# A two-layer encoder trunk on one core: the MLP's down projection by Strassen's seven products

## The chip, the cores and the metric

One core of a Trainium2 chip runs the whole kernel in one launch. The metric is the device time of that launch in microseconds (us), as the median of several runs. Engines are called by their names in the profile: PE (TensorE, matmuls), DVE (VectorE), ACT (ScalarE), POOL (GpSimd), SP (SyncE, which here only issues transfers).

## The reference

The input is 512 tokens of width 1024 in float32. There are two layers and a final RMSNorm. What matters of a layer:

```python
h = rms_norm(x, norm_mix[l]); proj = h @ w_in[l]
...
x = x + jnp.concatenate([att, sgu], axis=-1) @ w_o[l]
h = rms_norm(x, norm_ffn[l])
x = x + jnp.square(jax.nn.relu(h @ w_up[l])) @ w_down[l]      # w_up 1024x4096, w_down 4096x1024
```

`att` is sliding-window attention and `sgu` a spatial gating unit; together they are called the mixer here. The change concerns the last line.

## The kernel before

**Precision.** Every large product is made of three matmuls in the type fp32r. Each factor is split in a high part (a cast to fp32r) and a low part (the value less its high part), and the three are high x low, high x high and low x high, added in PSUM (`three`, L282 to L291). So each weight tile of 128x1024 is loaded into one of four slots of `raw` (SP, L226), cast into `whi` by ACT (L547), and subtracted into `wlo` by POOL (L277). Slot n % 4 of `whi` and `wlo` is free again when PE has used weight n - 4 (`w_used`); `raw` is free when POOL has subtracted (`wait_low`).

**MLP.** The 4096 hidden columns are handled in four quarters of 1024. A quarter has 8 up tiles: `up` makes 128 hidden columns for all 512 tokens, 8 chunks x 3 matmuls of 512 columns, and each tile has a PSUM bank. DVE rectifies the bank into `z` (`rectified`, L990), ACT squares it into `pp` (L733) and casts it into `ahi` (L737), DVE subtracts into `alo` (L995, both inputs in SBUF). The down projection then has two halves of 512 output columns. `halves` goes over 4 weight tiles, 4 token tiles and 2 chunks with three matmuls each (L286 to L288); DVE adds the four banks of a half into the residual `xt` (`add`, L971). In the last quarter of a layer the second half is made tile by tile (`tiles`), so that the norm of the first token tiles (`squares` L558, `normed` L766, `turn` L315, `turned_high` L568, `turned_low` L773) goes on beside PE. The first three up tiles of a layer are made in an early and a late half of the tokens, so that the first ones need not wait for the last token tile's norm.

**Order of work.** Nothing is planned by a program. Each engine has one queue, in the order in which its block of the code is written, and waits on counting semaphores stand in it. ACT casts weight n + 4 before the square of up tile n, in the same queue. POOL does only the low parts, in the order of the weights. DVE does rectifications, low parts of the hidden tiles and the additions. Before all this PE runs ten matmuls on a tile of ones (L457), which DVE fills at L782.

Of the kernel before, what the change touches and what calls it, by code (L numbers as in the profile page):

```python
# [11 lines left out]
P = 128  # L12
DEPTH = 2
# [17 lines left out]

GV_POS, K_POS, Q_POS, V_POS, U_POS, WO_POS, MLP_POS = 0, 4, 5, 9, 10, 14, 22
PER_QUARTER = 2 * KC
# [4 lines left out]

MIX_PAIRS = ((4, 5), (6, 0), (1, 2), (3, 7))
PLAIN_PAIRS = ((0, 1), (2, 3), (4, 5), (6, 7))  # L40
# [10 lines left out]
def up_pos(q, m):  # L51
    return MLP_POS + q * PER_QUARTER + m


def down_pos(q, h, g):
    return MLP_POS + q * PER_QUARTER + KC + h * 4 + g
# [6 lines left out]
def added(l, stage, h, t):  # L63

    return l * 8 * (1 + QUARTERS) + stage * 8 + h * 4 + t + 1


def tiled(l, stage, h, t):

    return l * 6 * (1 + QUARTERS) + stage * 6 + h * 3 + t + 1  # L70


def build(nc, x, gains, weights, sinks, ws, bs, alibi, ident_in, out):
    with ExitStack() as ctx:
# [6 lines left out]
        raw = sb("raw", [P, SLOTS, D])  # L81
# [6 lines left out]
        ahi = sb("ahi", [P, KC, SEQ], F32R)  # L88
        alo = sb("alo", [P, KC, SEQ], F32R)
# [5 lines left out]
        kt = sb("kt", [P, CHUNK + SEQ])  # L95
        vt = sb("vt", [P, CHUNK + SEQ])
        qt = sb("qt", [P, NCH, 4, CHUNK])
        vband = sb("vband", [P, NCH, P])
        band = sb("band", [P, 4, NCH, P])
# [7 lines left out]

        ut = sb("ut", [P, 4, SEQ])
        gv = sb("gv", [P, NT, SEQ])
        z = sb("z", [P, 2, SEQ])  # L110
        pp = sb("pp", [P, 2, SEQ])
        sq = sb("sq", [P, 2, SEQ])
# [5 lines left out]

# [3 lines left out]
        ones = sb("ones", [P, SEQ])  # L122
        eps = sb("eps", [P, 2])
        root = sb("root", [P, 1])

        banks = [ctx.enter_context(nc.psum_tensor(f"bank{i}", [P, 512], F32)) for i in range(8)]

        raw_landed = [sem(f"raw_landed{s}") for s in range(SLOTS)]
# [6 lines left out]
        ones_set = sem("ones_set")  # L135
# [49 lines left out]
        hid_ready = sem("hid_ready")  # L185
        hid_hi = sem("hid_hi")
# [13 lines left out]
        def flat(c):  # L200
            return band[:, c, :, :].rearrange("p n k -> p (n k)")

        def xn(t):
            return flat(t % 2)

        def turn_bank(l, t, b):
            return bank(l, 2 * (t % 2) + b)
# [14 lines left out]
        def _(sp):  # L222
            def load(n):
                if n >= SLOTS:
                    wait_low(sp, n - SLOTS)
                sp.dma_start(raw[:, n % SLOTS, :], weights[n]).then_inc(raw_landed[n % SLOTS], 16)  # L226
# [20 lines left out]
            load(0)  # L247
            load_x(2)
            load(1)
            load_x(3)  # L250
            for l in range(DEPTH):
                for pos in range(2 if l == 0 else 0, PER_LAYER):
                    load(nth(l, pos))
# [4 lines left out]
                    if pos == up_pos(1, 0):  # L258
                        load_gain(2 * l + 2)

            for t in range(NT - 1):
                sp.wait_ge(out_ready, t + 1)
                sp.dma_start(out[t], flat(t)).then_inc(out_stored, 16)
            for h in range(2):
                sp.wait_ge(out_ready, NT + h)
                cols = slice(h * 512, (h + 1) * 512)
                sp.dma_start(out[NT - 1][:, cols], flat(NT - 1)[:, cols]).then_inc(out_stored, 16)
# [3 lines left out]
        def _(pool):  # L271
            pool.memset(eps[:, 0:1], EPS)
            pool.memset(eps[:, 1:2], 4 * EPS).then_inc(eps_set, 1)
            for n in range(DEPTH * PER_LAYER):
                if n not in LOW_BY_DVE:
                    pool.wait_ge(whi_ready, n + 1)
                    pool.tensor_tensor(wlo[:, n % SLOTS, :], raw[:, n % SLOTS, :], whi[:, n % SLOTS, :], ALU.subtract) \  # L277
                        .then_inc(low_by_pool, 1)

        @block.tensor  # L280
        def _(pe):
# [21 lines left out]
            def turn(norm, t):  # L303

                l = norm // 2
                pe.wait_ge(xn_ready, norm * NT + t + 1)
                if t >= 2:
                    pe.wait_ge(xlo_ready, norm * 8 + (t - 2) * 2 + 2)
                elif norm % 2:
                    pe.wait_ge(x_added, added(l, 0, 0, 2 * t + 1))  # L310
                elif norm:
                    pe.wait_ge(x_added, added(l - 1, QUARTERS, 0, 2 * t + 1))
                for b in range(2):
                    for c in range(4):
                        mm = pe.transpose(turn_bank(l, t, b)[:, tok(c)], xn(t)[:, tok(4 * b + c)], ident[:, :])  # L315
                    mm.then_inc(turned, 1)

            def gate_values(l, s4, tiles):
                n = nth(l, GV_POS + s4)
                wait_low(pe, n)  # L320
                for t in tiles:
                    if s4 == 0:
                        pe.wait_ge(xlo_ready, 2 * l * 8 + t * 2 + 2)
                        if l:
                            pe.wait_ge(x_added, added(l - 1, QUARTERS, 1, t))
                    for b in range(2):
                        mm = three(bank(l, 4 + t)[:, :], xhi[:, 2 * s4 + b, :], xlo[:, 2 * s4 + b, :], n,
                                   slice(b * 512, (b + 1) * 512), tok(t), s4 == 0 and b == 0, s4 == 3 and b == 1, True)
                    if t == NT - 1:
# [4 lines left out]
            def halves(l, stage, h, pairs, pos, hi, lo, before_chunk=None):  # L334

                for g in range(4):
                    n = nth(l, pos(h, g))
                    wait_low(pe, n)
                    for t in range(NT):
                        for b in range(2):  # L340
                            kc = pairs[g][b]
                            if before_chunk is not None and t == 0:
                                before_chunk(kc)
                            mm = three(bank(l, h_bank(stage, h) + t)[:, :], hi[:, kc, :], lo[:, kc, :], n,
# [5 lines left out]
            def tiles(l, stage, h, pairs, pos, hi, lo, after_tile):  # L350

                for t in range(NT):
                    for g in range(4):
                        n = nth(l, pos(h, g))
                        if t == 0:
                            wait_low(pe, n)
                        for b in range(2):
                            kc = pairs[g][b]
                            mm = three(bank(l, h_bank(stage, h) + t)[:, :], hi[:, kc, :], lo[:, kc, :], n,
# [7 lines left out]
            def h_bank(stage, h):  # L367
                return 4 * h if stage == 0 else 4 - 4 * h
# [9 lines left out]
            def scores(l, tp):  # L378
                pe.wait_ge(taken, l * 6 + 2 * tp + 3)
# [59 lines left out]
            def up(l, q, m, tokens=slice(0, SEQ)):  # L439
                o = bank(l, 4 + m if m < 4 else m - 4)  # L440
                if tokens.start == 0:
                    if q == 0:
                        pe.wait_ge(xlo_ready, (2 * l + 1) * 8 + tokens.stop // P * 2)
                        if m < 4:
                            pe.wait_ge(x_added, added(l, 0, 1, m))
                    else:
                        pe.wait_ge(x_added, added(l, q, m // 4, m % 4))
                elif q == 0:
                    pe.wait_ge(xlo_ready, (2 * l + 1) * 8 + 8)
                return columns(o, nth(l, up_pos(q, m)), xhi, xlo, tokens)  # L450

            def ready_hidden(l, q):
                return lambda kc: pe.wait_ge(hid_lo, l * (QUARTERS * KC) + q * KC + kc + 1)

# [623 lines left out]
```

## Time and profile before

| | us |
|---|---|
| median of 3 runs | 1012.36 |
| lowest and highest | 1010.86, 1012.49 |
| the profiled execution, its own time | 1011.46 |
| its span, first to last instruction | 1009.6 |

The mean granted clock of PE is 0.998 of full speed. The span is what the profile's times add up to; 1.9 us of the execution's own time lie around it. A matmul's duration in the profile is its latency, and neighbours overlap, so the pace is read from the distance of their starts. Idle time of an engine that isn't the bottleneck costs nothing.

### The profile page before, as it was taken

The page shows a single profiled execution, that of the slowest core. Times are in us where ns is not written, and L with a number is a line of the kernel's source. Part 1 is how long each engine was busy: PE and PEld are TensorE (multiplying, and loading weights), DVE is VectorE, ACT ScalarE, POOL GpSimd, SP SyncE. Part 2 cuts the span into 40 slices and gives each one's busy share as a digit, 9 for nine tenths or more (in the row PEclk, how much of TensorE's full clock was granted, in tenths as well). Part 3 has the DMA queues.
Part 4 walks back from the last instruction along what each step waited for, and adds up shares of the span by engine and source line. Part 5 has one row for each costly group of instructions (what it writes and reads, how often), then busy time and mean ns, then how long its engine had stood idle before and what let it go on. Part 6 is the DMA issues. An engine that isn't in the chain of part 4 may idle for free.

```text
span 1009.6 us, 11616 instructions
## 1 busy us (share of the span) xinstructions
PE 997.3 (99%) x4820; PEld 826.8 (82%) x4820; DVE 320.6 (32%) x468; ACT 377.2 (37%) x620; POOL 422.1 (42%) x177
## 2 busy tenths in 40 slices
PE   8999999999999999999999999999999999999997
PEld 5788789888888888888887888898888888888886
DVE  5575434221221222122338752422112212212223
ACT  5556425421431332233255663443124224323322
POOL 2554225444444444344246334254444444443440
PEclk9999999999999999999999999999999999999999
DMA  8332112332222222322134212132323222223212
GB/s 291 106 112 84 63 63 89 120 125 84 105 101 87 105 94 93 105 90 99 63 110 146 84 64 83 44 125 104 124 85 104 98 90 105 90 98 105 86 40 83
DMA packets 28819, 99.64 MB, mean 99 GB/s; under 512 B 4320, under 2 KB 4448, under 8 KB 28768
## 3 DMA queue, kind: packets, MB, share of 16 engines
q1 hardware_dynamic: 28176, 97.79, 28.0%
q10 hardware_dynamic: 592, 1.12, 0.3%
q8 instruction: 38, 0.62, 0.2%
q14 instruction: 13, 0.11, 0.0%
HBM read 96.80 MB, written 2.10 MB: 98 GB/s over the span
## 4 chain that ended last, share of the span: by engine, by line
PE 97%; ACT 1%; POOL 1%; DVE 0%; issue 0%; DVEq 0%; ACTq 0%
PE bank L286 15%; PE bank L289 15%; PE bank L287 15%; PE bank L288 15%; PE bank L290 15%; PE bank L291 15%; PE bank L315 1%; PE bank L457 1%; PE bank L389 1%; POOL wlo L277 1%; PE bank L424 1%; PE bank L434 1%; PE bank L415 1%; ACT whi L547 0%; ACT L613 0%; ACT pp L613 0%
## 5 line engine op out<-in xcount | busy, mean ns | idle before, releaser
L277 POOL TENSOR_TENSOR wlo<-raw,whi 128x1024 fp32r<-128x1024 f32 x171 | 421.8, 2470 | 562.5 <-ACT whi L547 562.5
L547 ACT ACTIVATE whi<-raw 128x1024 fp32r<-128x1024 f32 x172 | 181.3, 1058 | 495.2 <-PE bank L288 266.4
L289 PE MATMUL bank<-xhi,wlo 128*128 128x512 f32 (+1 forms) x720 | 271.9, 378 | 2.5 <-POOL wlo L277 2.5
L291 PE MATMUL bank<-xlo,whi 128*128 128x512 f32 (+1 forms) x720 | 270.2, 375 | 0.0
L290 PE MATMUL bank<-xhi,whi 128*128 128x512 f32 (+1 forms) x720 | 270.1, 375 | 0.0
L286 PE MATMUL bank<-wlo,ahi 128*128 128x512 f32 x640 | 249.8, 390 | 0.0
L288 PE MATMUL bank<-whi,alo 128*128 128x512 f32 x640 | 249.1, 389 | 0.0
L287 PE MATMUL bank<-whi,ahi 128*128 128x512 f32 x640 | 249.1, 389 | 0.0
L289 PEld LDWEIGHTS bank<-xhi,wlo 128*128 128x128 f32 x720 | 135.6, 188 | 28.0 <-issue 3.7
L291 PEld LDWEIGHTS bank<-xlo,whi 128*128 128x128 f32 x720 | 135.6, 188 | 24.5
L290 PEld LDWEIGHTS bank<-xhi,whi 128*128 128x128 f32 x720 | 135.6, 188 | 23.7
L971 DVE TENSOR_TENSOR xt<-bank,xt 128x512 f32<-128x512 f32 x80 | 55.3, 692 | 313.3 <-PE bank L288 313.3
L286 PEld LDWEIGHTS bank<-wlo,ahi 128*128 128x128 f32 x640 | 120.2, 188 | 25.6 <-issue 0.8
L288 PEld LDWEIGHTS bank<-whi,alo 128*128 128x128 f32 x640 | 120.2, 188 | 24.9
L287 PEld LDWEIGHTS bank<-whi,ahi 128*128 128x128 f32 x640 | 120.2, 188 | 24.6
L990 DVE TENSOR_SCALAR z<-bank 128x512 f32<-128x512 f32 x64 | 44.3, 692 | 264.0 <-PE bank L291 264.0
L995 DVE TENSOR_TENSOR alo<-pp,ahi 128x512 fp32r<-128x512 f32 x64 | 52.8, 825 | 8.3 <-ACT ahi L737 8.3
L737 ACT CAST ahi<-pp 128x512 fp32r<-128x512 f32 x64 | 39.8, 622 | 2.0
L733 ACT ACTIVATE pp<-z 128x512 f32<-128x512 f32 x64 | 39.3, 615 | 0.0
L558 ACT ACTIVATE gv<-xt 128x1024 f32<-128x1024 f32 x20 | 21.3, 1067 | 34.8 <-DVE xt L971 31.9
L568 ACT CAST xhi<-bank 128x512 fp32r<-128x512 f32 x32 | 17.1, 590 | 42.6 <-PE bank L315 42.6
L626 ACT ACTIVATE band<-band,negmax 128x128 f32<-128x128 f32 x64 | 24.8, 388 | 11.6 <-DVE negmax L863 11.6
(80 smaller groups left out, 478.9 us busy)
## 6 DMA issues: line engine op xcount, KB each, us to landing
raw<-weights_in SPq DMA_DIRECT2D x172, 512.0 KB, 3.2
xt<-x_in SPq DMA_DIRECT2D x4, 512.0 KB, 8.2
gbc<-gains_in SPq DMA_DIRECT2D x4, 512.0 KB, 4.2
out_t<-band SPq DMA_DIRECT2D x3, 512.0 KB, 2.6
gbc<-gains_in ACTq DMA_DIRECT2D x1, 512.0 KB, 6.7
bias<-alibi_in ACTq DMA_DIRECT2D x1, 512.0 KB, 8.7
wst<-ws_in SPq DMA_DIRECT2D x2, 256.0 KB, 6.1
bsb<-bs_in SPq DMA_DIRECT2D x4, 128.0 KB, 5.9
```

Of the source, the lines that this page charges most:

```text
L277: pool.tensor_tensor(wlo[:, n % SLOTS, :], raw[:, n % SLOTS, :], whi[:, n % SLOTS, :], ALU.subtract) \
L286: pe.matmul(o, hi[:, tokens], wlo[:, s, wc], start=first, stop=False)
L287: pe.matmul(o, hi[:, tokens], whi[:, s, wc], start=False, stop=False)
L288: return pe.matmul(o, lo[:, tokens], whi[:, s, wc], start=False, stop=last)
L289: pe.matmul(o, wlo[:, s, wc], hi[:, tokens], start=first, stop=False)
L290: pe.matmul(o, whi[:, s, wc], hi[:, tokens], start=False, stop=False)
L291: return pe.matmul(o, whi[:, s, wc], lo[:, tokens], start=False, stop=last)
L547: act.activation(whi[:, n % SLOTS, :], raw[:, n % SLOTS, :], ACT.Copy).then_inc(whi_ready, 1)
L737: act.copy(ahi[:, m, :], pp[:, m % 2, :]).then_inc(hid_hi, 1)
L971: dve.tensor_tensor(xt[:, t, cols], bank(l, b + t)[:, :], xt[:, t, cols], ALU.add).then_inc(x_added, 1)
L990: dve.tensor_scalar(z[:, m % 2, :], bank(l, 4 + m if m < 4 else m - 4)[:, :], 0.0, None, ALU.max) \
L995: dve.tensor_tensor(alo[:, m, :], pp[:, m % 2, :], ahi[:, m, :], ALU.subtract).then_inc(hid_lo, 1)
```

## The change

In each quarter the hidden activations, 512 tokens x 1024 hidden columns, are seen as 2x2 blocks A11 to A22 of 256 tokens x 512 columns, and the quarter's down weights as 2x2 blocks B11 to B22 of 512x512. The four output blocks come from seven products instead of eight. Each product has 4 chunks of 128 hidden columns, 2 token tiles and three matmuls of 512 columns, and uses 2 weight tiles of 128x1024.

The left factors are A11, A22 and five sums or differences of blocks. ACT squares into `hid`; of a pair of up tiles (the up tiles come in the order 0, 4, 1, 5, 2, 6, 3, 7) ACT casts A12, A11, A22 as far as they are factors (768 columns), DVE subtracts, makes the five sums, ACT casts the other 1024 columns, DVE subtracts again. The right factors are B11 and B22 as loaded and five sums, made by DVE in the `raw` slots, in place over blocks that are used up. `raw` has ten slots, six of them (`rawx`) in the place of mixer buffers; `fhi`, `flo`, `hid`, `z` lie in that place too. The products' banks are those that the up tiles of the quarter have left.

The order of a quarter's weights is: 8 up tiles, then two each for M3, M4, M2, M1, M6, M5, M7. In the last quarter of a layer M5 and M7 go by token tile, and the norms take the token tiles in the order 2, 3, 0, 1. The output is scaled in `xt` instead of `band`. The core of the diff:

```diff
+M3, M4, M2, M1, M6, M5, M7 = range(7)
+PRODUCTS = ((A11, 0, ((0, 1, 1), (1, 1, 1))), (A22, 1, ((0, 0, 1), (1, 0, 1))), (F2, 2, ((1, 0, 1), (1, 1, -1))),
+            (F1, 0, ((0, 0, 1), (1, 1, 1))), (F6, 1, ((1, 1, 1),)), (F5, 2, ((0, 1, 1), (0, 0, -1))),
+            (F7, 0, ((0, 0, 1),)))
+READ_BEFORE = {M1: M3, M6: M4, M5: M2, M7: M1}
+BLOCK_SLOT = (0, 4, 2, 8)
+PRODUCT_SLOT = (6, 2, 0, 0, 4, 8, 6)
 # PE
+            def product(l, q, r):
+                for j in range(PAIRS):
+                    if j % 2 == 0:
+                        wait_low(pe, nth(l, down_pos(q, r, j // 2)))
+                    if r in (M3, M2):
+                        pe.wait_ge(hid_lo, ((l * QUARTERS + q) * PAIRS + j) * 2 + (2 if r == M2 else 1))
+                    for k in range(2):
+                        if j == 0:
+                            product_banks(l, q, r, k)
+                        mm = product_step(l, q, r, j, k)
...
-                    halves(l, 1 + q, 0, PLAIN_PAIRS, pos, ahi, alo, ready_hidden(l, q))
+                    for r in (M3, M4, M2, M1, M6):
+                        product(l, q, r)
 # ACT
-                    for m in range(KC):
-                        hi(up_pos(q, m) + 4)
-                        hidden_square(q, m)
-                        hidden_high(q, m)
+                    for i in range(KC - 1):
+                        hi(up_pos(q, i) + 4)
+                        hidden_square(q, i)
+                        if i % 2:
+                            hidden_high(q, i // 2)
+                            factors_high(q, i // 2)
+                    hidden_square(q, KC - 1)
+                    hidden_high(q, PAIRS - 1)
+                    hi(up_pos(q, KC - 1) + 4)
+                    factors_high(q, PAIRS - 1)
+                    for r in range(len(PRODUCTS) if q < QUARTERS - 1 else M5):
+                        for g in range(2):
+                            hi(down_pos(q, r, g) + 4)
 # DVE
+                def factors(q, j):
+                    c = (l * QUARTERS + q) * PAIRS + j
+                    dve.wait_ge(hid_hi, 2 * c + 1)
+                    dve.tensor_tensor(flo[:, 0:F1 - A11, j, :], hid[:, A11:F1, :], fhi[:, 0:F1 - A11, j, :],
+                                      ALU.subtract).then_inc(hid_lo, 1)
+                    dve.tensor_tensor(hid[:, F2, :], hid[:, A21, :], hid[:, A22, :], ALU.add)
...
+                    dve.wait_ge(hid_hi, 2 * c + 2)
+                    dve.tensor_tensor(flo[:, F1 - A11:, j, :], hid[:, F1:A21, :], fhi[:, F1 - A11:, j, :],
+                                      ALU.subtract).then_inc(hid_lo, 1)
+                def sum_weights(r, g, a, b, op):
+                    dve.tensor_tensor(raw_at(PRODUCT_SLOT[r] + g), raw_at(a + g), raw_at(b + g), op) \
+                        .then_inc(weights_summed, 1)
+                def sum_w1(q, g):
+                    wait_low(dve, nth(l, down_pos(q, M2, g)))
+                    sum_weights(M1, g, BLOCK_SLOT[B11], BLOCK_SLOT[B22], ALU.add)
...
+                for q in range(QUARTERS):
+                    for j in range(2):
+                        rectified(q, 2 * j)
+                        rectified(q, 2 * j + 1)
+                        factors(q, j)
+                    sum_w3(q, 0)
+                    sum_w3(q, 1)
+                    sum_w4(q, 0)
+                    sum_w4(q, 1)
+                    rectified(q, 4)
+                    rectified(q, 5)
+                    factors(q, 2)
+                    sum_w6(0)
+                    rectified(q, 6)
+                    sum_w6(1)
+                    rectified(q, 7)
+                    factors(q, 3)
+                    add_product(q, M3, 0)
+                    add_product(q, M3, 1)
+                    sum_w1(q, 0)
+                    sum_w1(q, 1)
+                    add_product(q, M4, 0)
...
+                    add_product(q, M2, 1)
+                    sum_w7(q, 0)
+                    sum_w7(q, 1)
+                    add_product(q, M1, 0)
...
-            dve.memset(ones[:, :], 1.0).then_inc(ones_set, 1)
+            dve.memset(pp[:, :, :], 1.0).then_inc(warm_set, 1)
```

`product_step` is `three` for one chunk and token tile; `product_banks` waits until the bank's earlier content has been read (the product named in READ_BEFORE, or the rectification). ACT's cast of a weight that is a sum waits for `weights_summed`. `hidden_square` of an even up tile waits until the pair before has been subtracted. `add_product` adds or subtracts a bank of 128x512 into one or two blocks of `xt`, 24 operations a quarter. SP loads the same 172 weight tiles in another order.

## Rows read from the trace of the kernel before

**Rows 1.** The page's part 1: busy us, share of the span, instructions.
```profile
PE 997.3 (99%) x4820; PEld 826.8 (82%) x4820; DVE 320.6 (32%) x468; ACT 377.2 (37%) x620; POOL 422.1 (42%) x177
```
**Rows 2.** PE's waits: waiter, what ended the wait, total us, times, longest.
```profile
PE bank L289 <- POOL wlo L277: 2.5, 2, 1.3
PE bank L457 <- DVE ones L782: 1.4, 1, 1.4
PE bank L286 <- POOL wlo L277: 1.1, 1, 1.1
PE bank L286 <- DVE xlo L773: 0.8, 1, 0.8
```
**Rows 3.** DVE's timeline: the first rectifications of two quarters (start us, duration us).
```profile
340.45 0.69 DVE L990 TENSOR_SCALAR z<-bank 128x512 f32<-128x512 f32 x1 [4.75 <-PE bank L291]
...
427.49 0.69 DVE L990 TENSOR_SCALAR z<-bank 128x512 f32<-128x512 f32 x1 [4.75 <-PE bank L291]
```
**Rows 4.** Windows, up and down stage: busy us of PE, PEld, DVE, ACT, POOL; clock.
```profile
341.50:385.00 43.50, 43.50 (x194) 36.02 (x193) 10.86 (x15) 17.60 (x25) 19.20 (x8) 1.00 0.28 97
385.00:428.50 43.50, 43.50 (x194) 36.02 (x193) 6.23 (x9) 8.46 (x9) 19.19 (x8) 1.00 0.29 97
```
**Rows 5.** POOL's timeline, with the idle time before.
```profile
385.17 2.40 POOL L277 TENSOR_TENSOR wlo<-raw,whi 128x1024 fp32r<-128x1024 f32 x1 [3.04 <-ACT whi L547]
```
**Rows 6.** Timeline after the last up tile of that quarter, without PE.
```profile
378.53 0.69 DVE L990 TENSOR_SCALAR z<-bank 128x512 f32<-128x512 f32 x1 [4.15 <-PE bank L291]
378.59 1.06 ACT L547 ACTIVATE whi<-raw 128x1024 fp32r<-128x1024 f32 x1 [3.21 <-PE bank L291]
...
379.55 0.62 ACT L733 ACTIVATE pp<-z 128x512 f32<-128x512 f32 x1
379.73 2.40 POOL L277 TENSOR_TENSOR wlo<-raw,whi 128x1024 fp32r<-128x1024 f32 x1 [3.04 <-ACT whi L547]
380.20 0.62 ACT L737 CAST ahi<-pp 128x512 fp32r<-128x512 f32 x1
380.85 1.82 DVE L995 TENSOR_TENSOR alo<-pp,ahi 128x512 fp32r<-128x512 f32 x1 [1.04 <-ACT ahi L737]
```
**Rows 7.** Groups by form: busy us, mean ns; for L995 shortest, median, longest ns.
```profile
L547 ACT ACTIVATE whi<-raw 128x1024 fp32r<-128x1024 f32 x172 | 181.3, 1058 | 495.2 <-PE bank L288 266.4 <-PE bank L291 227.7 <-DMA raw<-weights_in 1.1
...
L971 DVE TENSOR_TENSOR xt<-bank,xt 128x512 f32<-128x512 f32 x80 | 55.3, 692 | 313.3 <-PE bank L288 313.3
...
L737 ACT CAST ahi<-pp 128x512 fp32r<-128x512 f32 x64 | 39.8, 622 | 2.0
...
L851 DVE SCALAR_TENSOR_TENSOR band<-bank,bias 128x128 f32<-128x128 f32 x8 | 2.3, 285 | 0.8 <-PE bank L389 0.8
...
L779 DVE TENSOR_TENSOR wlo<-raw,whi 128x1024 fp32r<-128x1024 f32 x1 | 1.2, 1225 | 0.5 <-ACT whi L547 0.5
...
L995 DVE TENSOR_TENSOR alo<-pp,ahi x64: 681/684/1823, 174.9 to 962.1; 128x512 fp32r<-128x512 f32 x64
```
**Rows 8.** Timeline in the mixer: DVE's operation first, POOL's inside it.
```profile
72.30 1.22 DVE L875 TENSOR_TENSOR band<-band,rden 128x1024 f32<-128x1024 f32 x1
72.46 3.32 POOL L277 TENSOR_TENSOR wlo<-raw,whi 128x1024 fp32r<-128x1024 f32 x1 [5.28 <-ACT whi L547]
```
**Rows 9.** Timeline in the mixer: four operations of DVE beside three of POOL.
```profile
53.27 5.21 POOL L277 TENSOR_TENSOR wlo<-raw,whi 128x1024 fp32r<-128x1024 f32 x2 [3.88 <-ACT whi L547]
...
53.72 8.71 DVE L840 TENSOR_TENSOR gv<-gv,grstd 128x512 f32<-128x512 f32 x4
59.37 2.51 POOL L277 TENSOR_TENSOR wlo<-raw,whi 128x1024 fp32r<-128x1024 f32 x1 [0.89 <-ACT whi L547]
```
**Rows 10.** Timeline at the start: the tile of ones and the matmuls on it.
```profile
0.91 0.48 DVE L782 MEMSET ones<- 128x512 f32 x1 [0.91 <-PEq L1070]
...
1.45 10.80 PE L457 MATMUL bank<-ones 128*128 128x512 f32 x20 [1.45 <-DVE ones L782]
```
**Rows 11.** The page's part 6: loads of weights, KB each, median us to landing.
```profile
raw<-weights_in SPq DMA_DIRECT2D x172, 512.0 KB, 3.2
```

More of the change, by code:

```diff
@@ L222, in _, with load, load_mix, load_up @@
         def _(sp):
[L223 to L226, printed above, removed]
+            def load(row, slot):
+                sp.dma_start(raw_at(slot), weights[row]).then_inc(raw_landed[slot], 16)
+            def load_mix(l, pos):
+                if pos >= 4:
+                    wait_low(sp, nth(l, pos - 4))
+                elif l:
+                    sp.wait_ge(weights_summed, summed_weights(l - 1, QUARTERS - 1, M7, pos % 2))
+                    if pos >= 2:
+                        wait_low(sp, nth(l - 1, down_pos(QUARTERS - 1, M1, pos % 2)))
+                load(l * LAYER_ROWS + pos, mix_slot(pos))
+            def load_up(l, q, i):
+                if q == 0 and i < 4:
+                    wait_low(sp, nth(l, MLP_POS - 4 + i))
+                elif q == 0:
+                    sp.wait_ge(w_used, nth(l, wo_pos(1, 3)) + 1)
+                elif i < 4:
+                    sp.wait_ge(weights_summed, summed_weights(l, q - 1, M7, i % 2))
+                    if i < 2:
+                        wait_low(sp, nth(l, down_pos(q - 1, M1, i)))
+                else:
+                    wait_low(sp, nth(l, down_pos(q - 1, M6 if i < 6 else M7, i % 2)))
+                load(l * LAYER_ROWS + MLP_POS + q * QUARTER_ROWS + i, i)
+            def load_block(l, q, b, g):
+                if b != B22:
+                    wait_low(sp, nth(l, up_pos(q, BLOCK_SLOT[b] + g)))
+                elif q == 0:
+                    sp.wait_ge(w_used, nth(l, wo_pos(1, 3)) + 1)
+                else:
+                    wait_low(sp, nth(l, down_pos(q - 1, M5, g)))
+                load(l * LAYER_ROWS + MLP_POS + q * QUARTER_ROWS + KC + 2 * b + g, BLOCK_SLOT[b] + g)
             def load_x(t):
@@ L919, in _ @@
                 variance(2)
-                gate(3, gv[:, 3, :])
+                gate_tile(3)
                 take(K_POS, by_chunk(kt[:, CHUNK:]))
@@ new lines, in _, with rectified @@
+                for t in range(NT):
+                    add(0, t)
+                for t in range(NT):
+                    add(1, t)
+                    if t:
+                        turned_low(2 * l + 1, t - 1)
+                    normed(2 * l + 1, t)
+                turned_low(2 * l + 1, NT - 1)
+                def rectified(q, i):
+                    c = (l * QUARTERS + q) * KC + i
+                    dve.wait_ge(w_used, nth(l, up_pos(q, i)) + 1)
+                    if i >= 2:
+                        dve.wait_ge(hid_ready, c - 1)
+                    dve.tensor_scalar(z[:, i % 2, :], bank(l, up_bank(q, i))[:, :], 0.0, None, ALU.max) \
+                        .then_inc(relu_ready, 1)
```

518 lines of the change are left out of this document (315 added, 203 removed).

## Prediction, made before the changed kernel was run

> **What bounds the kernel now.** I read the page's first part, then PE's own waits, then one quarter of the MLP in windows. PE is busy 99% of the span; POOL, the next, 42% [rows 1]. PE's listed waits come to 5.8 us in 1009.6 [rows 2]: each matmul that is dropped is time won, unless a wait takes its place. One quarter (up and down projection of 1024 hidden columns) runs from the first rectification at 340.45 to the next quarter's at 427.49: 87.04 us for 384 matmuls, 0.2267 us each [rows 3]; 24 of them are 5.44 us, the distance of the rectifications, and 12 are 2.72 us. A matmul's own 389 ns overlaps its neighbours'. In such a quarter DVE is busy 17 us, ACT 26, POOL 38 [rows 4]. These three lie under PE, POOL with 3.04 us idle before each weight [rows 5].
>
> **What the change removes.** The down projection of a quarter goes from 2 halves x 4 weights x 4 tiles x 2 x 3 = 192 matmuls to 7 products x 4 chunks x 2 tiles x 3 = 168, of the same shape. 24 x 0.2267 = 5.44 us, x8 quarters = 43.5 us. PE alone would need 81.6 us a quarter.
>
> **What it adds.** A quarter has 22 weight tiles instead of 16. POOL's subtraction takes 2.40 us [rows 6], so in the products it has 2.40 of each 2.72 us. ACT casts 6 more, 1.06 us each. DVE gets ten sums of 128x1024 (two SBUF inputs; 1.225 us as the like operation at L779), 24 additions of 0.692 into xt instead of 8, and per pair of hidden tiles a subtraction of 768 columns, five sums of 256 and a subtraction of 1024. By the rows of 128, 512 and 1024 columns (0.285, 0.684, 1.225 us) I estimate 0.41 for 256 (the next one issues 0.34 later) and 0.955 for 768; on ACT 0.84 for a cast of 768, between 0.622 and 1.058 [rows 7]. DVE has about 4x4.2 + 10x1.2 + 24x0.69 + 8x0.69 = 51 us in 82. That fits as a sum. It is the order, and one shared resource, that doesn't.
>
> **The resource.** The last L995 of a quarter (both inputs in SBUF) takes 1.82 us instead of 0.684: issued at 380.85, inside POOL's 379.73 to 382.13, it ends 0.54 after POOL [rows 5, 6, 7]. The other way, a 128x1024 DVE operation of 72.30 to 73.52 makes POOL's operation issued at 72.46 last 3.32: it ends 2.40 after 73.38 [rows 8]. L840 shows the turn-taking: four operations of 0.68 on DVE took 8.7 us beside a busy POOL, one for each POOL operation [rows 9]. So an SBUF+SBUF operation on DVE blocked by POOL ends (own time - 0.13) after POOL's end, and POOL's runs 2.40 from 0.13 before DVE's end. Operations with one input in PSUM (L971's additions into xt, L990's rectification) stay at 0.69, though POOL works through much of both stages [rows 3, 7].
>
> The Trainium skill, "SBUF — State Buffer", section "Who interferes with whom", has it as a rule: a DVE instruction with two SBUF inputs and a GpSimd one that reads SBUF exclude each other, the second waiting out the first in full. The trace agrees but for the 0.13 us of overlap; by the page's strict form the forecast would be under 1 us a quarter later.
>
> **One quarter by hand**, in us from its start. Up tile i ends at 5.44(i+1), so the products would begin at 43.5. After a tile's end E, rows 5 and 6 give a pattern [rows 5, 6]: DVE rectifies until E+0.69, ACT casts the next weight from E+0.06 to E+1.12 and squares until E+1.64, POOL subtracts from E+1.20 to E+3.60. The durations are those above; a step that waits for another starts 0.03 after it, and an operation with nothing to wait for issues 0.08 before its predecessor's recorded end.
> - Pair 1 (tiles 2 and 3; E = 21.76): the cast of 768 ends at E+2.52; its subtraction is blocked by POOL and ends at E+3.60+0.82 = E+4.42. Then five sums to E+6.12, ACT's cast of the 1024 to E+7.21, the last subtraction to E+8.47 = 30.2.
> - DVE's queue then has four weight sums ahead of tile 4's rectification. The first releases ACT's cast (31.4 to 32.5) and POOL (32.6); POOL blocks one of the two last: done at 37.0 instead of 34.8.
> - Tile 4, 5 rectified by 38.2 (tile 5's would be due at 32.6). On ACT a weight cast lies ahead of square 5: cast of 768 at 40.7, POOL 39.4 to 41.8 blocks the subtraction: 42.6; sums 44.3, cast 45.4, subtraction 46.6.
> - Sum W6(0) issues at 46.55, just behind POOL's, which blocks it: 50.0. Tile 6: 50.6; W6(1) 51.75; tile 7 rectified at 52.4 (its PE work ended at 43.5). Square 53.0, cast 53.9, subtraction 54.9.
> - The first product M3 can do three of its four chunks (18 x 0.2267 = 4.1 us); the fourth needs that subtraction. Due at 47.4 to 47.6, there at 54.9: **PE waits 7.3 us**.
> - M3 ends 56.25, M4 61.7. M2's first weight: ACT's cast stands behind the cast of the last factors (POOL delays one of their sums by 2.4): 60.8, POOL to 63.4. Wait 1.7.
> - M1's weight is a sum over M2's raw slot: it waits for POOL on M2's first weight (63.4), is blocked by the second (65.8), done 66.9; W1(1) 68.05 in front of POOL, which ends 70.5; M2 ended 68.8. Wait 1.7.
> - From there POOL goes at 2.40 a weight, the two W7 sums taking 0.95 each out of it: M6 waits 0.3 and 0.6. M6 ends 82.3, M5 87.8, M7 93.2.
> So 93.2 us instead of 87.0: 11.6 of waits against 5.44 won, +6.2 x8 = +49.3.
>
> **The edges.** In a layer's last quarter M7 runs inside M5's tiles, so its weights are needed 2.7 earlier, behind the same POOL queue (86.8, 89.2): M7's second pass ends 96.0, +2.8 x2 = 5.6. The first quarter's tiles 0 to 2 come in halves (w_used of tile 1 at 14.5 instead of 10.9): its DVE chain is 1.4 later, x2 = 2.8. At layer 0's end the turns start one tile pair later, and DVE stands in turned_low behind them: 1.5. At the start the memset of pp is twice L782's 0.485, ahead of the warm-up that ends last at 12.25: 0.5 [rows 10]. POOL's and ACT's own queues gain no other step. SP: the same 172 loads of 3.2 us [rows 11]; the latest slot in a quarter (B12, after POOL on up tile 5) is filled at about 18, wanted at 30: nothing. If it failed, DVE's first weight sum, and so tile 4, would be late. Buffers sharing a place: up tiles 4 to 7 load after the output projection; tile 4 is wanted over 12 us later: nothing. READ_BEFORE's waits: M3's additions end 63.5 for M1 at 70.5; the others have more. The last tile's tail is as before.
>
> Sum on the profiled execution: 1011.46 + 49.3 + 5.6 + 2.8 + 1.5 + 0.5 = 1071.2. The median is 0.9 above that execution, so **1071**.
>
> **Bounds.** The least that the rows allow for the lock is that blocked operations overlap well and the later waits are absorbed: then only M3's 7.3 stays. The most is all blocked 256 sums taking turns with POOL: four more turns of 2.4 less the idle of POOL there, 2 a quarter: 1087. DVE's sums can't cost less than nothing: without any blocking the same chain gives 47.7 at M3, a wait near 0.4.
>
> **Rivals.**
> (a) The later waits vanish, M3's stays: 1011.5 - 43.5 + 58.4 + 3.3 = 1030. For it: they are small differences of long chains. 12%.
> (b) It ends faster: POOL and DVE hardly meet, since the weight sums, subtractions and casts depend on each other and may fall into POOL's idle time; the chain reaches M3's fourth chunk at 47.7, just in time. 1011.5 - 43.5 + 4 + 0.5 = 972. It decides in its favour once the waits of a quarter are under 5.44. For it: POOL is idle 3.04 of each 5.44 in the up stage, and the shared resource is held 22x2.40 + 10x0.95 + 4x2.3 = 72 us of 82. Against: three of the four meetings above are forced by the order in which ACT issues; rows 5 and 6 show one in every quarter. 16%, all that lies under 1010 included.
> (c) PE's clock falls in the 7.3 us wait. It was granted 1.00 in every stretch here, but PE never stood over 1.3 us [rows 2, 4]. At the lower level, 1.2 GHz, a matmul would be spaced 0.453 (an estimate: twice 0.2267). Over M3's last 6 and M4's 24 that is +6.8, of which M2's and M1's waits take 3.4: +3.4 x8, 1098. If only half of them are slow, the waits take all of it: the forecast stands. 10%.
> The Trainium skill, "TensorE: Matmul & The Clock Gate", section on the HAM clock gate, says that an idle PE falls to half the clock and has to earn it back; by it (c) or its harmless half happens. No row of this trace shows a fall.
> (d) PE count: that the change doesn't drop 24 matmuls a quarter is excluded by its loops.
>
> **Numbers.** Forecast 62%, own range 1055 to 1087; (a) 12%, (c) 10%, (b) 16%. The range from 1024 to 1100 holds the forecast, (a) and most of (c). A measurement can tell 0.2%, 2 us, from no change. Faster 0.16, same 0.01, slower 0.83.
>
> **What would show it.** PE waiting for DVE's flo once a quarter, about 7 us, and for POOL's wlo 4 to 6 times a quarter, 0.3 to 1.7 each; quarters of 93 us between first rectifications; DVE's sums of weights at over 3 us where POOL runs; PE's busy share near 90%. It is wrong if the flo wait is under 2 us, if blocked sums stay at 1.2, or if PE stays at 98%. A granted clock under 0.97 would be (c).

## The result, and the profile after

The changed kernel takes 1084.34 us (median of 4 runs, 1083.08 to 1085.98) against 1012.0 for the kernel before: ratio 1.0717, 95% interval 1.0697 to 1.0738. Slower by 7.2%, inside the range of 1024 to 1100 and the narrower one of 1055 to 1087, and 13 us above the 1071 that I forecast. Its profiled span is 1084.1 us.

The page of the changed kernel, parts 1 and 2 (busy tenths in 40 slices of the span, PEclk the granted clock):

```profile
PE 992.1 (92%) x4628; PEld 800.4 (74%) x4628; DVE 673.9 (62%) x838; ACT 445.3 (41%) x668; POOL 570.0 (53%) x225
...
PE   8999999789979979997889999996999799799976
...
PEclk9999999989989999998999999998999899899989
```

Against [rows 1], PE has 192 matmuls fewer, as it should, and DVE's busy time has doubled, part of it waiting for POOL. PE's slices show eight dips in the MLP, and the clock's digits dip with seven of them. PE's waits:

```profile
PE bank L437 <- DVE flo L1199: 58.4, 8, 8.3
PE bank L437 <- POOL wlo L428: 19.2, 27, 1.6
PE bank L440 <- POOL wlo L428: 2.5, 2, 1.3
PE bank L462 <- DVE hid L967: 2.1, 2, 1.2
```

The two lines of [rows 2] for POOL have become 29 waits, and at the top stands one wait per quarter, 7.3 us in the mean, for `flo`: the fourth chunk of M3. A quarter's length, from the first rectifications on DVE's timeline, as in [rows 3]:

```profile
264.38 0.69 DVE L1192 TENSOR_SCALAR z<-bank 128x512 f32<-128x512 f32 x1 [4.78 <-PE bank L442]
...
358.31 0.69 DVE L1192 TENSOR_SCALAR z<-bank 128x512 f32<-128x512 f32 x1 [4.76 <-PE bank L442]
```

93.93 us, against 87.04 before. This quarter starts at 258.94 (264.38 - 5.44). The same stretch of the timeline, without PE but for the end of its wait:

```profile
291.54 4.56 DVE L1214 TENSOR_TENSOR raw<-raw 128x1024 f32<-128x1024 f32 x2
291.66 3.35 POOL L428 TENSOR_TENSOR wlo<-rawx,whi 128x1024 fp32r<-128x1024 f32 x1 [7.36 <-ACT whi L735]
296.02 1.27 DVE L1192 TENSOR_SCALAR z<-bank 128x512 f32<-128x512 f32 x2
...
298.39 2.41 POOL L428 TENSOR_TENSOR wlo<-rawx,whi 128x1024 fp32r<-128x1024 f32 x1 [3.38 <-ACT whi L735]
...
299.52 1.83 DVE L1199 TENSOR_TENSOR flo<-hid,fhi 128x512 fp32r<-128x512 f32 x1 [2.22 <-ACT fhi L930]
...
304.36 1.49 DVE L1207 TENSOR_TENSOR flo<-hid,fhi 128x1280 fp32r<-128x1280 f32 x1 [1.33 <-ACT fhi L934]
305.37 2.71 POOL L428 TENSOR_TENSOR wlo<-raw,whi 128x1024 fp32r<-128x1024 f32 x1 [4.56 <-ACT whi L735]
305.77 3.38 DVE L1214 TENSOR_TENSOR rawx<-raw,rawx 128x1024 f32<-128x1024 f32 x1
309.08 0.68 DVE L1192 TENSOR_SCALAR z<-bank 128x512 f32<-128x512 f32 x1
309.68 1.21 DVE L1214 TENSOR_TENSOR rawx<-raw,rawx 128x1024 f32<-128x1024 f32 x1
...
310.81 0.68 DVE L1192 TENSOR_SCALAR z<-bank 128x512 f32<-128x512 f32 x1
...
312.83 0.69 DVE L1199 TENSOR_TENSOR flo<-hid,fhi 128x512 fp32r<-128x512 f32 x1 [1.35 <-ACT fhi L930]
...
313.58 0.79 PE L437 MATMUL bank<-wlo,fhi 128*128 128x512 f32 x1 [6.96 <-DVE flo L1199]
```

Three stretches of DVE are over their own length here, each with a POOL operation around it: a sum W4 (the pair takes 4.56 instead of 2.35), the subtraction of pair 2 (1.83 for 0.69) and W6(0) (3.38 for 1.21). The table puts the hand-made schedule beside the trace, in us from the quarter's start:

| | by hand | trace |
|---|---|---|
| W4 done | 37.0 | 37.2 |
| last subtraction of pair 2 done | 46.6 | 46.9 |
| W6(0) done | 50.0 | 50.2 |
| last tile rectified | 52.4 | 52.6 |
| subtraction for M3's fourth chunk done | 54.9 | 54.6 |
| the quarter's end | 93.2 | 93.9 |

What the forecast gave as an open case is in the windows of that stretch (span; busy PE, PEld, DVE, ACT, POOL; then the granted clock, DMA share and GB/s):

```profile
304.00:308.00 4.00, 2.62 (x12) 1.78 (x10) 3.64 (x2) 1.29 (x2) 2.63 (x1) 1.00 0.00 0
308.00:312.00 4.00, 0.00 (x0) 0.00 (x0) 3.49 (x4) 1.11 (x2) 0.07 (x1) 0.57 0.00 0
312.00:316.00 4.00, 2.42 (x6) 1.94 (x7) 3.17 (x4) 1.73 (x3) 2.17 (x1) 0.50 0.02 4
316.00:320.00 4.00, 4.00 (x14) 3.14 (x13) 2.67 (x4) 2.59 (x3) 0.72 (x2) 0.65 0.01 2
320.00:324.00 4.00, 4.00 (x19) 3.22 (x18) 4.00 (x6) 0.58 (x1) 4.00 (x2) 1.00 0.00 0
```

During PE's wait the clock goes from 1.00 to 0.50, which is 1.2 GHz, and it is back at 1.00 about 5 us after PE starts again at 313.58: by 0.65 in the window from 316, at about 318.8. At half the pace that is some 2.6 us of work lost. The matmuls there start 0.427 us apart, 12 steps in a row, where the forecast's rival (c) had 0.453 for 30 or 15 of them.

The difference of the spans, stretch by stretch (from first rectifications, as above):

| stretch | before | after | difference | forecast |
|---|---|---|---|---|
| start to the first quarter | 171.5 | 174.1 | +2.7 | +0.5 |
| first quarter of layer 0, of layer 1 | 81.9, 81.9 | 90.3, 90.2 | +16.6 | +15.2 |
| the four quarters in the middle | 348.2 | 375.8 | +27.6 | +24.6 |
| last quarter of layer 0 and the mixer | 238.1 | 254.9 | +16.8 | +10.5 |
| last quarter to the end | 88.0 | 98.8 | +10.8 | +9.0 |

The differences add up to 74.5 us against a forecast of 59.8; the profiled execution is the longest of the four runs, so this is more than the 13 us between the medians.

### The profile page after: what moved, and what is told of

It is laid out like the page before. It is cut to its first block, busy times and chain, and to the rows that moved or that the text cites. A ratio compares the mean times of both kernels' runs of the same rounds, so it can differ in the third digit from the quotient of the medians.

```text
span 1084.1 us, 11885 instructions
## 1 busy us (share of the span) xinstructions
PE 992.1 (92%) x4628; PEld 800.4 (74%) x4628; DVE 673.9 (62%) x838; ACT 445.3 (41%) x668; POOL 570.0 (53%) x225
## 4 chain that ended last, share of the span: by engine, by line
PE 49%; DVE 25%; ACT 11%; POOL 10%; issue 4%; DVEq 0%; ACTq 0%
POOL wlo L428 10%; PE bank L440 8%; PE bank L442 8%; PE bank L441 8%; PE bank L437 7%; PE bank L439 6%; PE bank L438 6%; DVE raw L1214 6%; DVE rawx L1214 5%; DVE flo L1199 4%; ACT fhi L934 3%; ACT whi L735 3%; DVE hid L1203 2%; DVE xt L1252 2%; ACT fhi L930 2%
## 5 line engine op out<-in xcount | busy, mean ns | idle before, releaser
L428 POOL TENSOR_TENSOR wlo<-raw,whi 128x1024 fp32r<-128x1024 f32 x123 | 312.8, 2561 | 327.7 <-ACT whi L735 327.7
L428 POOL TENSOR_TENSOR wlo<-rawx,whi 128x1024 fp32r<-128x1024 f32 x96 | 257.6, 2702 | 171.6 <-ACT whi L735 171.5
L437 PE MATMUL bank<-wlo,fhi 128*128 128x512 f32 x448 | 188.0, 420 | 75.4 <-DVE flo L1199 58.4
L735 ACT ACTIVATE whi<-raw 128x1024 fp32r<-128x1024 f32 x124 | 129.3, 1055 | 139.4 <-PE bank L439 73.2
L438 PE MATMUL bank<-whi,fhi 128*128 128x512 f32 x448 | 182.3, 407 | 0.0
L439 PE MATMUL bank<-whi,flo 128*128 128x512 f32 x448 | 181.7, 406 | 0.0
L437 PEld LDWEIGHTS bank<-wlo,fhi 128*128 128x128 f32 x448 | 88.1, 197 | 111.8 <-DVE flo L1199 61.9
L735 ACT ACTIVATE whi<-rawx 128x1024 fp32r<-128x1024 f32 x96 | 100.6, 1056 | 158.6 <-PE bank L442 68.5
L1252 DVE TENSOR_TENSOR xt<-xt,bank 128x512 f32<-128x512 f32 x192 | 120.3, 678 | 62.9 <-PE bank L439 62.4
L439 PEld LDWEIGHTS bank<-whi,flo 128*128 128x128 f32 x448 | 87.8, 196 | 21.2
L438 PEld LDWEIGHTS bank<-whi,fhi 128*128 128x128 f32 x448 | 88.3, 197 | 18.8
```

What stands on the lines that cost most here:

```text
L428: pool.tensor_tensor(wlo[:, n % SLOTS, :], raw_at(source(n)[0]), whi[:, n % SLOTS, :], ALU.subtract) \
L437: pe.matmul(o, hi[:, tokens], wlo[:, s, wc], start=first, stop=False)
L438: pe.matmul(o, hi[:, tokens], whi[:, s, wc], start=False, stop=False)
L439: return pe.matmul(o, lo[:, tokens], whi[:, s, wc], start=False, stop=last)
L735: act.activation(whi[:, n % SLOTS, :], raw_at(slot), ACT.Copy).then_inc(whi_ready, 1)
L1252: dve.tensor_tensor(block, block, bank(l, down_bank(q, r, k))[:, :], ALU.add if sign > 0 else ALU.subtract).then_inc(x_added, 1)
```

## The experiments

All are compared with the kernel before, at 1011 to 1012 us. "Quarter" is the length of the second quarter of layer 0 between first rectifications, where not said otherwise.

**POOL reads nothing.** The low part of every weight is left out; POOL writes zeros instead, for about the same time.

```diff
-                    pool.tensor_tensor(wlo[:, n % SLOTS, :], raw_at(source(n)[0]), whi[:, n % SLOTS, :], ALU.subtract) \
-                        .then_inc(low_by_pool, 1)
+                    for part in range(2):
+                        pool.memset(wlo[:, n % SLOTS, :].bitcast(F32), 0.0).then_inc(part_set, 1)
+                        done += 1
+                        pool.wait_ge(part_set, done)
+                    pool.memset(wlo[:, n % SLOTS, 0:256].bitcast(F32), 0.0).then_inc(low_by_pool, 1)
```

> POOL's subtraction (reads raw and whi) is replaced by three writes of zeros into the same weight tile, 2.25 times its columns, which read nothing; the low part of every weight is left out. The order of all waits stays. Theory A (what DVE's two-input operations and POOL exclude is POOL's reading): no operation of DVE is over its own length, the fourth chunk of M3 waits under 1 us instead of 7.3 per quarter, PE's clock stays at 1.00, and the time is 972 to 985 if POOL's three writes take no more than 2.4 us together. Theory B (the chain of rectification, square, cast, subtraction and sums is too long by itself): the wait stays over 4 us per quarter and the time over 1030. Theory C (POOL's rate is the bound): waits for wlo stay, and the time follows the length of POOL's writes.

Measured: 990.91 us, ratio 0.9794 (0.9777 to 0.9810), granted clock 0.998, quarter 83.2. Its groups by form, and PE's waits:

```profile
L431 POOL MEMSET wlo<- 128x1024 f32 x438 | 419.1, 957 | 474.9 <-ACT whi L740 462.0
...
L434 POOL MEMSET wlo<- 128x256 f32 x219 | 68.4, 312 | 12.6
...
L1204 DVE TENSOR_TENSOR flo<-hid,fhi 128x512 fp32r<-128x512 f32 x32 | 22.1, 692 | 55.2 <-ACT fhi L935 55.2
L1219 DVE TENSOR_TENSOR raw<-raw,rawx 128x1024 f32<-128x1024 f32 x16 | 19.5, 1221 | 5.0 <-POOL wlo L434 5.0
```

```profile
PE bank L442 <- DVE flo L1204: 3.1, 8, 0.6
...
PE bank L442 <- POOL wlo L434: 1.3, 2, 0.7
```

POOL's three writes take 0.957 + 0.957 + 0.312 = 2.23 us, little less than the 2.40 of the subtraction, and DVE's queue, ACT's queue and all waits are those of the changed kernel. Yet the subtraction that had 1.54 us in the mean has 0.69, the sums are back at 1.22, and the fourth chunk waits 0.4 us instead of 7.3. So it is POOL's reading that DVE's operations with two SBUF inputs exclude, and this exclusion is what made the change slower: without it the seven products beat the kernel before by 2%. Theories B and C fall: the writes are 0.17 us shorter than the subtraction, and even if all of that counted at each of the 219 weights it would be 38 us of the 93. The time missed its own range by 6 us. The likely reason is the buffers' place, shown further on, by which I estimate 168 x 0.0057 us in each of eight quarters and 384 x 0.0066 in the output projections, 10 us; no run has POOL's writes with the buffers first.

**DVE's weight sums cut to one column.** The right factors are then unsummed but for that column.

```diff
-                    dve.tensor_tensor(raw_at(PRODUCT_SLOT[r] + g), raw_at(a + g), raw_at(b + g), op)
+                    dve.tensor_tensor(raw_at(PRODUCT_SLOT[r] + g)[:, 0:1], raw_at(a + g)[:, 0:1], raw_at(b + g)[:, 0:1], op)
```

> DVE's ten weight sums per quarter are cut to one column each (the right factors are then wrong but for that column); every wait and the order stay. Theory A: M3's fourth chunk no longer waits (its subtraction ends 2.7 us after the last up tile), the quarter is 82 to 83, the time 972 to 985. Theory B (the factor sums and casts of the hidden tiles are what is late): the wait at M3 stays over 4 us and the time over 1030.

Measured: 1008.55 us, ratio 0.9968 (0.9957 to 0.9980), quarter 84.6. PE's waits:

```profile
PE bank L437 <- POOL wlo L428: 15.4, 12, 1.7
...
PE bank L437 <- DVE flo L1199: 1.7, 2, 0.8
```

Two of the one-column sums on DVE's timeline, the first beside a POOL operation, the second alone:

```profile
204.99 2.36 DVE L1214 TENSOR_TENSOR rawx<-raw,rawx 128x1 f32<-128x1 f32 x1
...
207.87 0.14 DVE L1214 TENSOR_TENSOR rawx<-raw,rawx 128x1 f32<-128x1 f32 x1
```

The wait at M3 is gone but for 1.7 us in the first quarters. The edit doesn't take the meetings away: a sum of one column takes 0.15 us by itself and up to 2.4 where it meets POOL's reading, so the run doesn't separate the sums' length from their meetings with POOL. The time is 24 us above the range that I expected. The quarter's 84.6 us are 3.0 over the 81.6 that PE alone would need: by the distances of its starts PE loses 2.1 us in it at two weights that come late from POOL, and the wider spacing takes 1.0 (168 x 0.0057, by the buffers' place). Cutting the sums gives less than letting them run unblocked: 1008.55 against 990.91 us.

**W6 later.** The two sums go behind the last factors.

```diff
-                    sum_w6(0)
                     rectified(q, 6)
-                    sum_w6(1)
                     rectified(q, 7)
                     factors(q, 3)
+                    sum_w6(0)
+                    sum_w6(1)
```

> The two sums W6 move from between the last rectifications to behind the last factors. Theory A by hand: M3's fourth chunk waits 2.4 us instead of 7.3, M2 2.3 + 0.7 instead of 1.7, M1 5.5 instead of 1.7, since its sums now come later on DVE: the wait moves, a quarter stays within 1 us of 93, time 1070 to 1084, clock above 0.98 because no wait is over 6 us. Rival (M3's wait alone sets the time): the quarter shortens by 4.9, time 1045.

Measured: 1094.1 us, ratio 1.0815 (1.0799 to 1.0831), quarter 95.2 (264.01 to 359.17). PE's waits in that quarter, and its windows:

```profile
PE bank L437 <- POOL wlo L428: 5.5, 3, 5.1
PE bank L437 <- DVE flo L1199: 2.5, 1, 2.5
```

```profile
308.00:312.00 4.00, 3.22 (x9) 2.55 (x10) 3.97 (x5) 0.96 (x1) 2.59 (x1) 0.68 0.02 4
...
324.00:328.00 4.00, 0.11 (x1) 0.00 (x0) 4.00 (x6) 2.28 (x3) 1.22 (x1) 0.81 0.00 0
328.00:332.00 4.00, 2.79 (x7) 2.21 (x8) 4.00 (x7) 1.73 (x2) 4.00 (x3) 0.50 0.01 2
332.00:336.00 4.00, 4.00 (x16) 3.23 (x15) 4.00 (x2) 1.06 (x1) 4.00 (x2) 0.83 0.04 9
```

The wait moved as worked out: 2.5 at M3 (2.4 expected), 5.1 at M1 (5.5 expected). The rival, by which M3's wait alone sets the time, is out. But the time rose, to 10 us above the range that I gave, and the granted clock was 0.96 where I had expected over 0.98. The clock went to 0.50 in M1's wait too, though that was 5.1 us, and it fell even at M3's shorter one of 2.5 us, just after PE had started again at 308.8: 0.68 in the window from 308. Behind M1 no wait is left that could take in the slow stretch. The waits are 8.0 us against 8.1 in the changed kernel, the quarter 1.2 us longer. That the second slow stretch is what makes it longer is read from these rows; no run of this version kept PE busy in its waits.

**PE kept busy in its wait.** 28 matmuls into the bank that M4 overwrites.

```diff
+                    if r == M3 and j == PAIRS - 1:
+                        pe.wait_ge(relu_ready, (l * QUARTERS + q) * KC + 2 * PRODUCTS[M4][1] + 1)
+                        for _ in range(28):
+                            pe.matmul(bank(l, down_bank(q, M4, 0))[:, :], fhi[:, 0, 2, tok(0)],
+                                      whi[:, nth(l, down_pos(q, M3, 1)) % SLOTS, 0:512], start=True, stop=True)
```

> 28 extra matmuls (28 x 0.2267 = 6.3 us) run in PE's wait for M3's fourth chunk, into the bank that M4 overwrites afterwards. Theory A (the clock's fall to half during the wait is mostly absorbed by M2's and M1's later waits): the granted clock goes from 0.97 to 0.99 or 1.00, a quarter shortens from 93.9 to about 93.2, the time from 1084 to 1077 to 1080. Rival (the clock costs what it takes away, some 3.4 us a quarter): 1055 to 1060. If the clock has no part: 1084, unchanged.

Measured: 1084.9 us, ratio 1.0725 (1.0709 to 1.0741), granted clock 0.995, quarter 93.98 (93.93 in the changed kernel). PE's waits:

```profile
PE bank L438 <- POOL wlo L429: 30.9, 31, 1.7
PE bank L438 <- DVE flo L1205: 6.8, 8, 1.9
```

The clock is back and the time isn't; my own expectation of 1077 to 1080 was missed. POOL's waits rose from 19.2 to 30.9 us, 1.5 us a quarter, and in the quarter shown above from 1.1 to 3.1: what the slow stretch took, M2's and M1's waits for POOL give back, as the forecast had it for the mild form of (c). At this place the clock costs nothing. In the version with W6 later, at a place with nothing behind it, it seems to.

**The place of the buffers.** In the changed kernel the products' matmuls are not spaced 0.2267. PE's timeline in M5, three in a row:

```profile
349.19 0.39 PE L437 MATMUL bank<-wlo,fhi 128*128 128x512 f32 x1
349.42 0.40 PE L438 MATMUL bank<-whi,fhi 128*128 128x512 f32 x1
349.65 0.40 PE L439 MATMUL bank<-whi,flo 128*128 128x512 f32 x1
```

Those from 345.5 to 350.5 are 0.2324 apart, those of the output projection from 124 to 134 0.2332, where the kernel before has 0.2267 in its output projection and its down projection. The shape and the loop of the output projection are unchanged, but `ahi`, `alo`, `fhi` and `flo`, which PE loads as weights, now lie behind small buffers. Four kernels change nothing but that place:

```diff
 changed kernel, buffers first
         xlo = sb("xlo", [P, KC, SEQ], F32R)
+        (mixer buffers, fhi, flo, hid, z, rawx declared here)
         gbc = sb("gbc", [P, D])
 changed kernel, 36 bytes or 4 bytes more ahead of them
         root = sb("root", [P, 1])
+        pad = sb("pad", [P, 9])        (or [P, 1])
 kernel before, buffers last
-        ahi = sb("ahi", [P, KC, SEQ], F32R)
-        alo = sb("alo", [P, KC, SEQ], F32R)
...
         root = sb("root", [P, 1])
+        ahi = sb("ahi", [P, KC, SEQ], F32R)
+        alo = sb("alo", [P, KC, SEQ], F32R)
```

> Only the place of the buffers changes: mixer buffers, fhi, flo, hid, z and rawx are declared right behind xlo, as ahi and alo were in the kernel before, ahead of the small buffers (whose sizes are no multiples of 64 bytes). In the changed kernel a matmul of the products is spaced 0.2327 us and one of the output projection 0.2335, against 0.2267 in the kernel before; the up projection kept 0.2267. Theory P (the place of the tile that PE loads as weights costs this): the products go back to 0.2267, 12 matmuls to 2.72, and the time falls by 4 to 10 us, less than the 10.6 us that PE's pace gives by itself, since POOL sets part of the products. Rival (it is the banks or waits of the products): spacing and time stay, 1084.

> The kernel before, with ahi and alo declared behind the small buffers. Theory P: the matmuls that load ahi and alo as weights (1536 of the down projections, 384 of the output projections) go from 0.2267 to about 0.233, and the time rises by 9 to 13 us. Rival: no change within 2 us.

> The changed kernel with one unused buffer of 36 bytes per partition in front of the mixer's and MLP's buffers. Added up, the small buffers before it are 28 bytes over a multiple of 64. Theory P (the start address of the tile loaded as weights counts, by its remainder to 64): spacing in the products 0.2267 and the time near the 1079 of the version with the buffers first. Rival (it is the region of the memory): spacing 0.2327, time 1084.

> The same with a buffer of 4 bytes: the start is then 32 bytes over a multiple of 64. If a multiple of 32 bytes is enough, spacing 0.2267 and 1079; if it has to be 64, spacing near 0.2327 and 1084. I hold the second for likelier, without a row for it.

| kernel | us | ratio (95%) | spacing, output projection | spacing, down projection or products |
|---|---|---|---|---|
| before | 1011.9 | | 0.2267 | 0.2267 |
| before, buffers last | 1023.39 | 1.0111 (1.0095 to 1.0128) | 0.2333 | 0.2323 |
| changed | 1084.34 | 1.0717 (1.0697 to 1.0738) | 0.2332 | 0.2324 |
| changed, buffers first | 1078.91 | 1.0665 (1.0649 to 1.0681) | 0.2267 | 0.2267 |
| changed, 36 bytes more | 1081.61 | 1.0692 (1.0676 to 1.0708) | 0.2289 | 0.2292 |
| changed, 4 bytes more | 1083.90 | 1.0723 (1.0705 to 1.0741) | 0.2333 | 0.2333 |

The output projection is read from 124 to 134, the products from 345.5 to 350.5, the down projection of the two versions of the kernel before from 388 to 400.

The place is worth 11.5 us in the kernel before (by the table 1536 matmuls x 0.0056 and 384 x 0.0066, 11.1), and 5.4 in the changed one, where POOL sets part of the pace. It isn't the products' banks or waits. Which property of the address counts is not settled: 4 bytes more leave time and spacing where they were, and 36 bytes give back only part, so the rule that I had (the remainder to 64 by my sum of the sizes) is at best half right.

**Reordered, and its order alone.** By the theory of the exclusion, a low part costs the shared resource 2.40 us on POOL and about 1 on DVE. With the buffers first, DVE takes the low parts of M4's and M2's weights and one of M6's, ACT casts an up tile's factors ahead of the next weight, and W4, W3, W6 are spread. The second kernel has the same order with all low parts on POOL.

```diff
+LOW_BY_DVE = (0,) + tuple(nth(l, up_pos(q, i)) for l in range(DEPTH) for q in range(QUARTERS) for i in (10, 11, 12, 13, 17))
 # ACT
+                    for j in range(3):
+                        hi(u + 2 * j + 4)
+                        hidden_square(q, 2 * j)
+                        hidden_square(q, 2 * j + 1)
+                        hidden_high(q, j)
+                        factors_high(q, j)
+                        hi(u + 2 * j + 5)
+                    hi(u + 10)
+                    hidden_square(q, 6)
+                    hidden_square(q, 7)
+                    hidden_high(q, 3)
+                    hi(u + 11)
+                    hi(u + 12)
+                    factors_high(q, 3)
 # DVE: rectified 0, 1, factors 0, W4(0), rectified 2, 3, factors 1, W3(0), W3(1), rectified 4, 5, factors 2,
 #      rectified 6, W4(1), rectified 7, low(10), factors 3 with low(11) inside, low(12), low(13), W6, W1,
 #      additions of M3, M4, M2, low(17), W7, the rest as before
```

> A version made by the theory of the changed kernel: same arithmetic, same products, buffers first; five of a quarter's low parts (both weights of M4 and M2, one of M6) go from POOL (2.40 us of the shared resource) to DVE (about 1); ACT casts an up tile's factors ahead of the next weight; the sums W4 and W6 are spread. Theory A: M3's fourth chunk waits under 1 us, other waits of PE about 1 to 2 us a quarter, a quarter 83 to 84.5 us, the time 976 to 992, below both kernels. Theory B (the chain is too long or DVE too full whatever POOL does): waits of over 4 us a quarter stay, the time over 1012.

> The reordered version with all low parts back on POOL: the order of the casts and sums alone. Theory A (what limits the products is the shared resource, held 2.40 us by a low part on POOL and about 1 on DVE): M4's and M2's low parts on POOL block the factor sums, the last subtraction and W6, so M2 and M1 wait 3 to 5 us together; a quarter 86 to 89 us, the time 1020 to 1042. Rival (the order did it): within 5 us of the 1000 of the reordered version.

Measured: 1000.13 us, ratio 0.9885 (0.9871 to 0.9900), quarter 83.3 (252.72 to 336.02), granted clock 0.995; and with all low parts on POOL 1047.98 us, ratio 1.0360 (1.0344 to 1.0375), quarter 89.3. PE's waits, first of the one, then of the other:

```profile
PE bank L437 <- POOL wlo L428: 15.9, 15, 1.6
PE bank L437 <- DVE flo L1203: 4.1, 2, 2.1
```

```profile
PE bank L437 <- POOL wlo L428: 45.3, 21, 3.9
PE bank L437 <- DVE flo L1203: 4.4, 2, 2.2
```

The reordered version beats both kernels, by 1.2% and by 8%; it missed its range of 976 to 992 by 8 us, with its quarter inside the expected 83 to 84.5: the range had no term for the ends of the layers and the seams (the last quarter of layer 0 and the mixer take 243.4 us, 5.3 more than in the kernel before). Order and place alone bring 36 us of the 84 from the changed kernel; moving 5 of 22 low parts from POOL to DVE brings the other 48, though DVE is the busier of the two. This pair alone doesn't tell a shorter queue on POOL from a shared resource held for less time; that the exclusion is at work rests on the run in which POOL reads nothing. The waits are where the theory has them: nearly none in the fourth chunk (only in the first quarters, 2.1 each), and POOL's in the products. The second kernel is 6 us above its range; a wait of 3.9 us at M1 and a clock of 0.981 stand in its profile.

## Why the prediction was right, and where it was off

**What bounds the kernel, and what the change removes.** Right: 24 matmuls a quarter dropped, and most of it would have been time won: with POOL's reading gone the quarter takes 83.2 us against 87.0.

**The shared resource.** Right, and shown. That DVE's subtractions and sums exclude POOL's reading came from one subtraction per quarter and a few operations in the mixer [rows 6, 8, 9]; the run in which POOL only writes shows it by itself. The rule of the Trainium skill ("SBUF — State Buffer", section "Who interferes with whom") also says that a GpSimd instruction which only writes doesn't contend with such a DVE instruction: the trace agrees, with 0.69 us instead of 1.54 for the same subtraction.

**The quarter by hand.** Right to 0.3 us at each step up to M3's wait, although one size in it was wrong. The cast and subtraction of an up pair take 512 columns first (A11 and A22) and 1280 after, not 768 and 1024: I read A12 into the first group. The sum is the same 1792, the early step shorter and the late one longer, so the chain came out alike; that was luck. The description of the change ahead of the prediction has the same slip.

**M2's, M1's and M6's waits.** Off in size: 1.7 + 1.7 + 0.9 = 4.3 forecast, 1.1 in all in the quarter shown, 3.1 there when PE was kept busy. The slow clock (2.6) and the wider spacing (1.0) took their place, and so the quarter's end differs by 0.7 only: the sum was right because one thing stood in for another.

**The clock, rival (c).** Its mechanism happened, its price didn't: the half-pace stretch ends early enough that M2's and M1's waits take it in. The forecast had both forms, gave (c) only 10%, and would have done better to state the fall as likely and its cost as the open point. The Trainium skill, "TensorE: Matmul & The Clock Gate", section on the HAM clock gate, says that an idle PE drops to half: the traces agree, 0.50 in a wait of 7 us and in one of 5.1 us.

**Rival (b)**, unblocked: 972 worked out, 991 measured with the exclusion taken away; the 0.4 us of wait that the forecast gave for that case was measured too (3.1 us in 8), though its own times, 47.7 against 47.4 to 47.6, come to 0.1 to 0.3. Its condition (waits below 5.44 us a quarter) was the right one. Rival (a) is what the W6 experiment denies: a later wait doesn't vanish, it moves and grows.

**What was missing**, 13 us. The step that was mis-sized is the sentence that the 168 matmuls are "of the same shape" and so cost 0.2267 each: same shape, other place. Declaring the buffers first gives back 5.4 of the 13, and in the profiles 2.3 before the first quarter (first rectification at 171.8 instead of 174.1), where I had only the memset. The largest miss of the table is at the last quarter of layer 0 and the mixer: +16.8 for +10.5. The buffers first give back 2.7 there. I counted 1.5 for the turns; PE waited 2.1 us for `hid`, which [rows 2] doesn't have, and 1.1 for `wlo` behind that. And then the clock falls, with nothing behind it that takes it in: the next wait comes 22 us later and is 1.3 us long, as in the kernel before.

```profile
548.00:552.00 4.00, 2.70 (x13) 2.12 (x14) 3.46 (x8) 3.35 (x7) 4.00 (x2) 0.86 0.16 45
552.00:556.00 4.00, 4.00 (x15) 3.18 (x13) 1.78 (x1) 1.51 (x2) 4.00 (x2) 0.71 1.05 270
```

That is about 3.4 us at half the pace, 1.4 to 1.7 us lost by my estimate. With the buffers first the clock stays at 1.00 at that place, so part of their 2.7 may be this; the terms were not separated, and the waits of M7's pass lie in the stretch too. At the very end I had said that the tail was as before:

```profile
1003.25 0.69 DVE L971 TENSOR_TENSOR xt<-bank,xt 128x512 f32<-128x512 f32 x1 [1.65 <-PE bank L288]
```

```profile
1076.32 2.07 DVE L1252 TENSOR_TENSOR xt<-xt,bank 128x512 f32<-128x512 f32 x3
```

The first is the kernel before, with the last matmul ending at 1003.22; the second the changed one, with the last matmul ending at 1077.15. M5's two additions wait behind the third tile's output in DVE's queue, and the third addition, which takes the last matmul's result, starts 0.5 us later than it could.

## What to carry to other kernels

Before giving DVE more work because it is two thirds idle, look for its operations with two SBUF inputs and for what POOL reads meanwhile: their times add up, and a chain that alternates between them pays at each meeting what is left of the POOL operation (here 1.1 us for a subtraction, 2.2 for a sum). Schedule by hand one period with the blocked durations, read from the few rows where the two already meet; here that was right to 0.3 us over 55. And when buffers are moved, compare the spacing of the matmuls that load them, even in stages that the change doesn't touch.

## What the runs showed that I had not expected

- The spacing of matmuls of 512 columns depends on where the tile lies that PE loads as weights: 0.2267 or 0.232 to 0.233 us, 0.229 at a third place; 11.5 us in the kernel before by declaring two buffers later. The up projection, which loads `whi` and `wlo` as weights, stayed at 0.2267 in the version of the kernel before whose buffers were moved.
- A fall of PE's clock can cost nothing (28 extra matmuls brought the clock from 0.970 to 0.995 and the time from 1084.3 to 1084.9), if a wait for another engine stands behind it.
- POOL's write-only operations of 2.23 us left DVE's operations with two SBUF inputs at their own length to within 0.01 us, while one of a single column took 2.36 us instead of 0.14 beside a POOL operation that reads.
